# A MoE decoder layer on one core: the last stage gets a buffer for every tile's rows and moves the norm's products from GpSimd to VectorE

## The chip, the cores and the metric

The kernel runs on one core of one Trainium2 chip. The metric is device time in microseconds (us) for one execution of the whole program. Times before are the median of three runs; the profile is one more execution, recorded by the hardware profiler. Engines are TensorE (PE), VectorE (DVE), ScalarE (ACT), GpSimd (POOL) and SyncE (SP), which issues most of the transfers.

## The reference

One step of a hybrid decoder layer for 512 prompt tokens and 8 sample tokens (T = 520, D = 1024). The input is projected, three token mixers run (an SSD, an HGRN2 and a dilated attention), their outputs are merged and projected, and a first layer norm gives x1. A mixture of experts follows, 4 of 32 experts for each token, and a second residual with its norm. The change lies in the tail of the last two:

```
y = sum over the 4 chosen experts of gate[token, k] * (act_k @ w2[e_k] + b2[e_k])
x = layernorm(ALPHA * x1 + y) * ln2_g + ln2_b          # ALPHA = 2 ** 0.25, all f32
```

## The kernel before

The program is a sequence of stages with a barrier between them: load of x, the three mixers with the input projection running beside them, merge, output projection with the first norm, routing, the experts, and last `combine`. The experts write each chosen row, act_k @ w2[e_k] without the bias b2, to `ybuf` in device memory, four rows of 1024 floats for each token, one after the other.

`combine` is the stage that is changed. Tokens are cut into five tiles (`TILES`): four of 128 tokens and one of 8, the sample tokens. For each tile c, in order:

- TensorE multiplies the transposed gates `GT` by `b2` (the expert biases), two matmuls of 512 columns, into one of four pairs of PSUM banks (L2649).
- VectorE forms ALPHA * x1 + that product (L2659), then adds the four chosen rows, each times its gate (four instructions at L2663). Each instruction waits for the one before it.
- The layer norm's parts follow (class `LayerNorm`, which the output projection uses too): `statistics` on VectorE (L2163 twice, L2165, L2167), `root` on ScalarE (the square root, L2180), `factors` on VectorE (L2173, L2175), `scale` on ScalarE (L2185, one pass over the tile), and `finish` on GpSimd (the product with the gain at L2190, the sum with the shift at L2192, 128x1024 each, in place).
- SyncE stores the tile (L2639).

All of it lies in one arena of on-chip memory, 6 slots of 4096 floats per partition: two slots for the chosen rows (a tile's 4 x 1024 floats fill one), then x1 of all five tiles, the norm's gain and shift, its statistics, and b2. SyncE issues, in this order: x1 of the four full tiles (L2626), x1 of the sample tile (L2627), b2 (L2628), gain and shift, each broadcast to 128 partitions (L2629, L2630), and the chosen rows of tiles 0 and 1 (L2622). The first five count on one semaphore, `s_ld`, and TensorE, VectorE and GpSimd wait for all five before their first instruction. The rows of tile c + 2 are issued when the last row of tile c has been added, as they use its buffer.

Tile c's `finish` on GpSimd runs while VectorE works on tile c + 1.

Of the kernel before, what the change touches and what calls it, by code (L numbers as in the profile page):

```python
# [8 lines left out]
ALU = mybir.AluOpType  # L9
# [4 lines left out]
D = 1024  # L14
KT = D // 128
TP = 512
TS = 8
T = TP + TS
NC = TP // 128
# [7 lines left out]
NE, TOPK, FF = 32, 4, 1024  # L27
# [16 lines left out]
SLOT = 4096  # L44
# [20 lines left out]
def linker(eng, sem):  # L65

    count = [0]

    def link(ins):
        count[0] += 1  # L70
        ins.then_inc(sem, 1)
        eng.wait_ge(sem, count[0])
    return link
# [12 lines left out]
class Mem:  # L86
# [68 lines left out]

    def combine_memory(self, ctx):

        self.arena = self.sb(ctx, "combine_arena", [128, 6 * SLOT])

    def slot(self, i):  # L160
        return self.arena[:, i * SLOT:(i + 1) * SLOT]
# [1749 lines left out]
TILES = [(c * 128, 128) for c in range(NC)] + [(TP, TS)]  # L1911
NT = len(TILES)
# [232 lines left out]
class LayerNorm:  # L2145
# [41 lines left out]
    def finish(self, pool, c):  # L2187
        x, bn, R = self.tile(c)
        pool.wait_ge(self.s_xn, c + 1)
        pool.tensor_tensor(x, x, self.gain[0:R], ALU.mult).then_inc(self.s_g, 1)  # L2190
        pool.wait_ge(self.s_g, c + 1)
        pool.tensor_tensor(x, x, self.shift[0:R], ALU.add).then_inc(self.s_n, 1)  # L2192
# [412 lines left out]
def combine(nc, m, t, o, x1d, ybuf, gates, GT):  # L2605

    with ExitStack() as ctx:  # L2607
        st = Stage(nc, ctx, "f")
        rows = [m.slot(i).rearrange("p (k d) -> p k d", k=TOPK) for i in range(2)]
        x1 = m.arena[:, 2 * SLOT:2 * SLOT + NT * D].rearrange("p (c d) -> p c d", c=NT)  # L2610
        lng, lnb = m.slot(4)[:, 0:D], m.slot(4)[:, D:2 * D]
        bn = m.slot(4)[:, 2 * D:2 * D + 64]
        b2 = m.slot(5)[0:NE, 0:D]
        s_ld, s_mm, s_v, s_out, s_r = (st.sem(n) for n in ("ld", "mm", "v", "out", "r"))
        norm = LayerNorm(st, bn, lng, lnb, x1)
        s_n = norm.s_n
        s_rows = [st.sem(f"rows{i}") for i in range(2)]
        block = ctx.enter_context(nc.Block())

        def load_rows(sp, c):  # L2620
            a, R = TILES[c]
            sp.dma_start(rows[c % 2][0:R], ybuf[TOPK * a:TOPK * (a + R)].rearrange("(q k) d -> q k d", k=TOPK)).then_inc(s_rows[c % 2], 16)  # L2622

        @block.sync
        def _(sp):
            sp.dma_start(x1[:, 0:NC, :], x1d[0:TP].rearrange("(c p) d -> p c d", p=128)).then_inc(s_ld, 16)  # L2626
            sp.dma_start(x1[0:TS, NC, :], x1d[TP:T]).then_inc(s_ld, 16)  # L2627
            sp.dma_start(b2, t["moe_b2"][0]).then_inc(s_ld, 16)  # L2628
            sp.dma_start(lng, t["ln2_g"][0].partition_broadcast(128)).then_inc(s_ld, 16)  # L2629
            sp.dma_start(lnb, t["ln2_b"][0].partition_broadcast(128)).then_inc(s_ld, 16)  # L2630
            for c in range(2):
                load_rows(sp, c)
            for c, (a, R) in enumerate(TILES):
                if c + 2 < NT:
                    sp.wait_ge(s_r, c + 1)
                    load_rows(sp, c + 2)
                sp.wait_ge(s_n, c + 1)
                dst = o["y_p"][0, a:a + R] if c < NC else o["y_s"][:, 0, :]
                sp.dma_start(dst, x1[0:R, c, :]).then_inc(s_out, 16)  # L2639
            sp.wait_ge(s_out, 16 * NT)  # L2640

        @block.tensor
        def _(pe):
            pe.wait_ge(s_ld, 80)
            for c, (a, R) in enumerate(TILES):
                if c >= 4:
                    pe.wait_ge(s_r, c - 3)
                for h in range(2):
                    last = pe.matmul(m.bank[0:R, 2 * (c % 4) + h, :], GT[:, a:a + R], b2[:, h * 512:(h + 1) * 512], start=True, stop=True)  # L2649
                last.then_inc(s_mm, 1)  # L2650

        @block.vector
        def _(dve):
            link = linker(dve, s_v)
            dve.wait_ge(s_ld, 80)
            for c, (a, R) in enumerate(TILES):
                x = x1[0:R, c, :]
                dve.wait_ge(s_mm, c + 1)
                link(dve.scalar_tensor_tensor(x.rearrange("p (h n) -> p h n", h=2), x.rearrange("p (h n) -> p h n", h=2), ALPHA,  # L2659
                                              m.bank[0:R, 2 * (c % 4):2 * (c % 4) + 2, :], ALU.mult, ALU.add))  # L2660
                dve.wait_ge(s_rows[c % 2], 16 * (c // 2 + 1))
                for k in range(TOPK):
                    ins = dve.scalar_tensor_tensor(x, rows[c % 2][0:R, k, :], gates[0:R, c, k:k + 1], x, ALU.mult, ALU.add)  # L2663
                    if k < TOPK - 1:
                        link(ins)
                ins.then_inc(s_r, 1)
                dve.wait_ge(s_r, c + 1)
                norm.statistics(dve, c)
                norm.factors(dve, c)

        @block.scalar
        def _(act):
            for c in range(NT):
                norm.root(act, c)
                norm.scale(act, c)

        @block.gpsimd
        def _(pool):
            pool.wait_ge(s_ld, 80)
            for c in range(NT):  # L2680
                norm.finish(pool, c)


def decoder_layer(nc, t, o):
    with ExitStack() as ctx:
# [30 lines left out]
        with ExitStack() as last:  # L2716
            m.combine_memory(last)
            combine(nc, m, t, o, x1d, ybuf, gates, GT)
# [60 lines left out]
```

## Time and profile before

| what | value |
|---|---|
| median of three runs | 2816.98 us (2813.73 to 2824.76) |
| profiled execution, its own time | 2808.66 us |
| profiled execution, span from first to last instruction | 2807.0 us |
| stage `combine`, from its first transfer issue to the end of the span | 2723.07 to 2807.0 us |
| mean granted TensorE clock over the span | 0.888 of full speed |
| instructions | 35407 |

The profile's page gives busy times of each engine over the whole span. Since the diff touches only the last stage, the views used below are cut to it: the chain of waits (what released each step, back from the last instruction), the timeline, busy time by windows, groups by line, and transfers. All times in them are in us from the span's start unless marked ns.

### The profile page before, as it was taken

Reading aid. Unit: us, or ns where it says so; the run is one execution under the profiler, and the core shown is the slowest. Engines: PE = TensorE matmul, PEld = TensorE weight load, DVE = VectorE, ACT = ScalarE, POOL = GpSimd, SP = SyncE. Lnnn points to the kernel's source line nnn. Section 1 sums busy time; section 2 is a strip of 40 time slices with the busy share of each in tenths; the row PEclk is TensorE's granted clock in tenths of the full one; section 3 lists DMA queues with packets and bytes.
Section 4 is the critical chain, followed back from the end, with each engine's and each line's share of the span. In section 5 each row is a group of like instructions: output and inputs, shape, how many; then the busy total and the mean of one; then the engine's idle time right before and its main releaser. Section 6 shows DMA issues by size and latency. Waiting matters only on the chain. (4 is left out here: it accounts for less than half of the span.)

```text
span 2807.0 us, 35407 instructions
## 1 busy us (share of the span) xinstructions
PE 2311.5 (82%) x13331; PEld 2014.9 (72%) x13331; DVE 1811.3 (65%) x1721; ACT 1357.0 (48%) x1283; POOL 332.6 (12%) x224
## 2 busy tenths in 40 slices
PE   6988887658768697758873999999999999999962
PEld 6988786658666597658852777777777877777750
DVE  2117543627755154445435888988889888888848
ACT  2115444253242255123312677777777777777741
POOL 0000102004300000010123011110111111111104
PEclk8889998879886799769976999999999999999985
DMA  3213225642145543354233899999999999999953
GB/s 109 65 39 100 69 80 162 202 133 72 32 128 161 156 126 114 136 197 138 76 122 128 306 370 369 368 376 370 378 374 375 370 367 369 372 369 368 372 217 133
DMA packets 288394, 615.25 MB, mean 219 GB/s; under 512 B 25876, under 2 KB 181952, under 8 KB 254572
## 3 DMA queue, kind: packets, MB, share of 16 engines
q1 hardware_dynamic: 254972, 554.68, 54.9%
q0 software_dynamic: 12112, 34.30, 3.2%
q10 hardware_dynamic: 21216, 24.95, 2.5%
q8 instruction: 67, 1.10, 0.2%
q14 instruction: 27, 0.22, 0.0%
HBM read 549.86 MB, written 66.64 MB: 220 GB/s over the span
## 5 line engine op out<-in xcount | busy, mean ns | idle before, releaser
L2514 DVE TENSOR_TENSOR ew_lo<-ew_raw,ew_hi 128x2048 fp32r<-128x2048 f32 x384 | 874.7, 2289 | 142.3 <-ACT ew_hi L2563 141.3
L2563 ACT CAST ew_hi<-ew_raw 128x2048 fp32r<-128x2048 f32 x384 | 732.8, 1916 | 288.4 <-PE bank L2466 223.2
L362 PE MATMUL bank<-x_hi,p_hi 128*128 128x256 f32 (+1 forms) x1184 | 370.7, 313 | 124.7 <-DVE p_lo L340 59.0
L362 PE MATMUL bank<-x_lo,p_hi 128*128 128x256 f32 (+1 forms) x1184 | 356.6, 301 | 0.0
L362 PE MATMUL bank<-x_hi,p_lo 128*128 128x256 f32 (+1 forms) x1184 | 355.0, 300 | 0.0
L362 PEld LDWEIGHTS bank<-x_hi,p_hi 128*128 128x128 f32 x1184 | 248.0, 209 | 145.2 <-issue 66.5
L2466 PE MATMUL bank<-ew_hi,ex_hi 128*128 128x512 f32 x1024 | 279.5, 395 | 0.4 <-DVE ex_lo L2519 0.4
L2466 PE MATMUL bank<-ew_hi,ex_lo 128*128 128x512 f32 x1024 | 275.4, 391 | 0.0
L2466 PE MATMUL bank<-ew_lo,ex_hi 128*128 128x512 f32 x1024 | 273.7, 389 | 0.0
L362 PEld LDWEIGHTS bank<-x_lo,p_hi 128*128 128x128 f32 x1184 | 247.9, 209 | 2.1 <-issue 2.1
L362 PEld LDWEIGHTS bank<-x_hi,p_lo 128*128 128x128 f32 x1184 | 246.1, 208 | 0.0
L2466 PEld LDWEIGHTS bank<-ew_hi,ex_hi 128*128 128x128 f32 x1024 | 190.7, 189 | 50.8 <-issue 6.5
L387 ACT COPY p_out<-bank 128x256 f32<-128x256 f32 (+1 forms) x140 | 51.8, 371 | 362.6 <-PE bank L362 357.8
L2466 PEld LDWEIGHTS bank<-ew_hi,ex_lo 128*128 128x128 f32 x1024 | 193.4, 189 | 40.7
L2466 PEld LDWEIGHTS bank<-ew_lo,ex_hi 128*128 128x128 f32 x1024 | 192.5, 188 | 40.1
L340 DVE TENSOR_TENSOR p_lo<-p_raw,p_hi 128x1024 fp32r<-128x1024 f32 x74 | 96.9, 1311 | 171.3 <-ACT p_hi L336 170.6
L2475 PE MATMUL bank<-ew_hi,act_hi 128*128 128x512 f32 x512 | 161.4, 397 | 2.6 <-DVE act_lo L2533 2.6
L2475 PE MATMUL bank<-ew_hi,act_lo 128*128 128x512 f32 x512 | 158.4, 391 | 0.0
L2475 PE MATMUL bank<-ew_lo,act_hi 128*128 128x512 f32 x512 | 158.4, 391 | 0.0
L2424 POOL DMA_INDIRECT choice_out<-ysb,moe_small x32 | 48.6, 1518 | 605.3 <-ACT ysb L2581 605.3
L336 ACT CAST p_hi<-p_raw 128x1024 fp32r<-128x1024 f32 x74 | 77.7, 1050 | 71.6 <-DMA p_raw<-in_w_in 71.6
L2475 PEld LDWEIGHTS bank<-ew_hi,act_lo 128*128 128x128 f32 x512 | 96.6, 189 | 20.4
(485 smaller groups left out, 3915.1 us busy)
## 6 DMA issues: line engine op xcount, KB each, us to landing
ew_raw<-in_moe_w SPq DMA_DIRECT2D x384, 1024.0 KB, 7.1
p_raw<-in_w_in SPq DMA_DIRECT2D x74, 512.0 KB
columns<-p_out ACTq DMA_DIRECT2D x74, 260.0 KB, 2.1
pa_w_raw<-in_w_in SPq DMA_DIRECT2D x10, 1024.0 KB
combine_arena<-choice_out SPq DMA_DIRECT2D x4, 2048.0 KB, 13.2
mg_gate<-columns SPq DMA_DIRECT2D x24, 260.0 KB, 4.2
cs_kv<-in_cache_kv_w SPq DMA_DIRECT2D x3, 2048.0 KB, 14.3
rows<-p_rows ACTq DMA_DIRECT2D x20, 256.0 KB, 2.3
```

Of the source, the lines that this page charges most:

```text
L336: act.copy(self.m.p_hi[:, i % 2], self.m.p_raw[:, i % 2]).then_inc(self.s_hi, 1)
L340: dve.tensor_tensor(self.m.p_lo[:, i % 2], self.m.p_raw[:, i % 2], self.m.p_hi[:, i % 2].bitcast(F32), ALU.subtract)\
L362: last = pe.matmul(out[:, 0:b - a], w[:, i % 2, k, :], x[:, k, a:b], start=(k == 0 and j == 0), stop=(k == KT - 1 and j == 2))
L387: act.copy(m.p_out[:, i % 3, a:b], out[:, 0:b - a]).then_inc(self.s_ev, 1)
L2424: pool.indirect_dma_start(out=ybuf, out_offset=bass.IndirectOffsetOnAxis(ap=irow, axis=0), in_=ysb[:], in_offset=None)\
L2466: last = pe.matmul(m.bank[:, n, :], x[:, k, :], w[:, p % RING, n * 512:(n + 1) * 512], start=False, stop=(k == KT - 1 and w is m.w_lo))
L2475: last = pe.matmul(m.bank[:, 4 + n, :], a[:, 2 * h + f, :], w[:, p % RING, c:c + 512], start=(h == 0 and f == 0 and a is m.act_hi and w is ...
L2514: dve.tensor_tensor(m.w_lo[:, p % RING, :], m.raw[:, p % RAW, :], m.w_hi[:, p % RING, :].bitcast(F32), ALU.subtract).then_inc(s_lo, 1)
L2563: act.copy(m.w_hi[:, p % RING, :], m.raw[:, p % RAW, :]).then_inc(s_hi, 1)
```

## The change

The arena grows from 6 to 8 slots, so that each of the five tiles has its own buffer for the chosen rows. All loads are issued at once, without a wait between them: b2 first, then for each tile its x1 and its rows; gain and shift follow the rows of tile 0. b2, the gains, each tile's x1 and each tile's rows have their own semaphores. TensorE waits for b2 alone; VectorE waits for each tile's x1 and rows where it uses them, and for the gains once, in tile 0. The stores follow behind the loads on SyncE. `finish` no longer runs on GpSimd, which has no instruction in the stage: VectorE does the product and the sum of tile c - 1 between the statistics and the factors of tile c, and those of the last tile at the end.

```diff
--- before.py
+++ after.py
@@ -155,7 +155,7 @@
 
     def combine_memory(self, ctx):
 
-        self.arena = self.sb(ctx, "combine_arena", [128, 6 * SLOT])
+        self.arena = self.sb(ctx, "combine_arena", [128, 8 * SLOT])
 
     def slot(self, i):
         return self.arena[:, i * SLOT:(i + 1) * SLOT]
@@ -2606,34 +2606,27 @@
 
     with ExitStack() as ctx:
         st = Stage(nc, ctx, "f")
-        rows = [m.slot(i).rearrange("p (k d) -> p k d", k=TOPK) for i in range(2)]
-        x1 = m.arena[:, 2 * SLOT:2 * SLOT + NT * D].rearrange("p (c d) -> p c d", c=NT)
-        lng, lnb = m.slot(4)[:, 0:D], m.slot(4)[:, D:2 * D]
-        bn = m.slot(4)[:, 2 * D:2 * D + 64]
-        b2 = m.slot(5)[0:NE, 0:D]
-        s_ld, s_mm, s_v, s_out, s_r = (st.sem(n) for n in ("ld", "mm", "v", "out", "r"))
+        rows = [m.slot(i).rearrange("p (k d) -> p k d", k=TOPK) for i in range(4)] + [m.slot(4).rearrange("p (k d) -> p k d", k=TOPK)]
+        x1 = m.arena[:, 5 * SLOT:5 * SLOT + NT * D].rearrange("p (c d) -> p c d", c=NT)
+        rest = m.arena[:, 5 * SLOT + NT * D:8 * SLOT]
+        lng, lnb, bn, b2 = rest[:, 0:D], rest[:, D:2 * D], rest[:, 2 * D:2 * D + 64], rest[0:NE, 2 * D + 64:3 * D + 64]
+        s_b2, s_gain, s_mm, s_v, s_out, s_r = (st.sem(n) for n in ("b2", "gain", "mm", "v", "out", "r"))
         norm = LayerNorm(st, bn, lng, lnb, x1)
         s_n = norm.s_n
-        s_rows = [st.sem(f"rows{i}") for i in range(2)]
+        s_x1, s_rows = ([st.sem(f"{n}{i}") for i in range(NT)] for n in ("x1_", "rows"))
+        own = range(TOPK)
         block = ctx.enter_context(nc.Block())
-
-        def load_rows(sp, c):
-            a, R = TILES[c]
-            sp.dma_start(rows[c % 2][0:R], ybuf[TOPK * a:TOPK * (a + R)].rearrange("(q k) d -> q k d", k=TOPK)).then_inc(s_rows[c % 2], 16)
 
         @block.sync
         def _(sp):
-            sp.dma_start(x1[:, 0:NC, :], x1d[0:TP].rearrange("(c p) d -> p c d", p=128)).then_inc(s_ld, 16)
-            sp.dma_start(x1[0:TS, NC, :], x1d[TP:T]).then_inc(s_ld, 16)
-            sp.dma_start(b2, t["moe_b2"][0]).then_inc(s_ld, 16)
-            sp.dma_start(lng, t["ln2_g"][0].partition_broadcast(128)).then_inc(s_ld, 16)
-            sp.dma_start(lnb, t["ln2_b"][0].partition_broadcast(128)).then_inc(s_ld, 16)
-            for c in range(2):
-                load_rows(sp, c)
+            sp.dma_start(b2, t["moe_b2"][0]).then_inc(s_b2, 16)
             for c, (a, R) in enumerate(TILES):
-                if c + 2 < NT:
-                    sp.wait_ge(s_r, c + 1)
-                    load_rows(sp, c + 2)
+                sp.dma_start(x1[0:R, c, :], x1d[a:a + R]).then_inc(s_x1[c], 16)
+                sp.dma_start(rows[c][0:R], ybuf[TOPK * a:TOPK * (a + R)].rearrange("(q k) d -> q k d", k=TOPK)).then_inc(s_rows[c], 16)
+                if c == 0:
+                    sp.dma_start(lng, t["ln2_g"][0].partition_broadcast(128)).then_inc(s_gain, 16)
+                    sp.dma_start(lnb, t["ln2_b"][0].partition_broadcast(128)).then_inc(s_gain, 16)
+            for c, (a, R) in enumerate(TILES):
                 sp.wait_ge(s_n, c + 1)
                 dst = o["y_p"][0, a:a + R] if c < NC else o["y_s"][:, 0, :]
                 sp.dma_start(dst, x1[0:R, c, :]).then_inc(s_out, 16)
@@ -2641,7 +2634,7 @@
 
         @block.tensor
         def _(pe):
-            pe.wait_ge(s_ld, 80)
+            pe.wait_ge(s_b2, 16)
             for c, (a, R) in enumerate(TILES):
                 if c >= 4:
                     pe.wait_ge(s_r, c - 3)
@@ -2652,33 +2645,39 @@
         @block.vector
         def _(dve):
             link = linker(dve, s_v)
-            dve.wait_ge(s_ld, 80)
+
+            def finish(c):
+                x, bn, R = norm.tile(c)
+                dve.wait_ge(norm.s_xn, c + 1)
+                dve.tensor_tensor(x, x, lng[0:R], ALU.mult).then_inc(norm.s_g, 1)
+                dve.wait_ge(norm.s_g, c + 1)
+                dve.tensor_tensor(x, x, lnb[0:R], ALU.add).then_inc(s_n, 1)
             for c, (a, R) in enumerate(TILES):
                 x = x1[0:R, c, :]
+                dve.wait_ge(s_x1[c], 16)
                 dve.wait_ge(s_mm, c + 1)
                 link(dve.scalar_tensor_tensor(x.rearrange("p (h n) -> p h n", h=2), x.rearrange("p (h n) -> p h n", h=2), ALPHA,
                                               m.bank[0:R, 2 * (c % 4):2 * (c % 4) + 2, :], ALU.mult, ALU.add))
-                dve.wait_ge(s_rows[c % 2], 16 * (c // 2 + 1))
-                for k in range(TOPK):
-                    ins = dve.scalar_tensor_tensor(x, rows[c % 2][0:R, k, :], gates[0:R, c, k:k + 1], x, ALU.mult, ALU.add)
-                    if k < TOPK - 1:
+                dve.wait_ge(s_rows[c], 16)
+                for k in own:
+                    ins = dve.scalar_tensor_tensor(x, rows[c][0:R, k, :], gates[0:R, c, k:k + 1], x, ALU.mult, ALU.add)
+                    if k < own[-1]:
                         link(ins)
                 ins.then_inc(s_r, 1)
                 dve.wait_ge(s_r, c + 1)
                 norm.statistics(dve, c)
+                if c == 0:
+                    dve.wait_ge(s_gain, 32)
+                else:
+                    finish(c - 1)
                 norm.factors(dve, c)
+            finish(NT - 1)
 
         @block.scalar
         def _(act):
             for c in range(NT):
                 norm.root(act, c)
                 norm.scale(act, c)
-
-        @block.gpsimd
-        def _(pool):
-            pool.wait_ge(s_ld, 80)
-            for c in range(NT):
-                norm.finish(pool, c)
 
 
 def decoder_layer(nc, t, o):
```

## Rows read from the trace of the kernel before

**Rows 1.** The page, its first line.
```profile
span 2807.0 us, 35407 instructions
```
**Rows 2.** Windows, last stage: length; busy (instructions) of PE, PEld, DVE, ACT, POOL; clock, DMA, GB/s.
```profile
2723.00:2807.00 84.00, 17.52 (x20) 5.50 (x20) 57.13 (x55) 8.49 (x11) 30.53 (x10) 0.50 0.44 166
```
**Rows 3.** Chain of waits, the front of the stage: start, us, what.
```profile
2723.07 0.37 SPq L2626
...
2724.81 9.61 DMA combine_arena<-in_ln_b
...
2734.46 3.79 PE bank L2649 x4
...
2738.35 1.23 DVE combine_arena L2659
```
**Rows 4.** Chain of waits, tile 1 to the start of tile 2.
```profile
2747.20 1.22 DVE combine_arena L2659
...
2749.77 3.26 DVE combine_arena L2663
...
2756.33 1.29 DVE combine_arena L2663
...
2759.21 0.17 DVE combine_arena L2167
...
2759.64 0.17 DVE combine_arena L2173
...
2759.96 1.22 DVE combine_arena L2659
```
**Rows 5.** Chain of waits, tile 4 and the end.
```profile
2786.72 1.28 DVE combine_arena L2663
...
2795.89 1.28 DVE combine_arena L2163 x2
...
2797.60 0.21 ACT combine_arena L2180
...
2797.84 0.16 DVE combine_arena L2173
...
2798.26 1.25 ACT combine_arena L2185
...
2801.94 2.36 POOLq L2607
```
**Rows 6.** Timeline, instructions merged: start, us, engine, line, count, [idle before, releaser].
```profile
2739.61 5.25 DVE L2663 SCALAR_TENSOR_TENSOR combine_arena<-combine_arena,work 128x1024 f32<-128x1024 f32 x4
...
2748.45 9.17 DVE L2663 SCALAR_TENSOR_TENSOR combine_arena<-combine_arena,work 128x1024 f32<-128x1024 f32 x4
2748.72 3.21 POOL L2190 TENSOR_TENSOR combine_arena<-combine_arena 128x1024 f32<-128x1024 f32 x1 [31.55 <-ACT combine_arena L2185]
...
2752.01 3.21 POOL L2192 TENSOR_TENSOR combine_arena<-combine_arena 128x1024 f32<-128x1024 f32 x1
...
2804.33 0.30 SPq L2639 DMA_DIRECT2D out_y_s<-combine_arena  x1
```
**Rows 7.** Groups by line and form, an earlier stage: busy us, mean ns, idle before.
```profile
L1421 DVE TENSOR_TENSOR b_b<-b_b,work 128x1024 f32<-128x1024 f32 x4 | 4.9, 1224 | 0.1
```
**Rows 8.** Windows, loads of the stage; columns as in rows 2.
```profile
2724.00:2726.70 2.70, 0.00 (x0) 0.00 (x0) 0.00 (x0) 0.37 (x1) 0.00 (x0) 0.50 0.90 250
2726.00:2730.00 4.00, 0.00 (x0) 0.00 (x0) 0.00 (x0) 0.00 (x0) 0.00 (x0) 0.50 1.03 422
2734.00:2744.00 10.00, 9.54 (x11) 3.81 (x12) 5.51 (x5) 0.00 (x0) 0.00 (x0) 0.50 0.92 393
```
**Rows 9.** Line L2622, loads of chosen rows: ns min/median/max, starts; us to landing.
```profile
L2622 SPq DMA_DIRECT2D combine_arena<-choice_out x5: 285/320/472, 2725.4 to 2770.4; - x5
...
DMA to landing us min/median/max: 8.2/13.2/18.3
```
**Rows 10.** Line L2607, SyncE's branch after its last store's wait.
```profile
L2607 SPq COMPARE_BRANCH  x1: 38/38/38, 2806.1 to 2806.1; - x1
```

## The prediction

> **What bounds the kernel now.** I read the page first: a span of 2807.0 us [rows 1]. The diff touches only the last stage, so I next asked for the busy time of each engine in that stage alone. It runs from 2723 to the end, 84 us or 3% of the span; VectorE (DVE) works for 57.1 us of it, GpSimd (POOL) for 30.5, ScalarE for 8.5, and TensorE runs at a granted clock of 0.50 (the 1.2 GHz level) [rows 2]. The whole stage could thus not give more than 3%, and everything before it stays as it is.
>
> Then the chain of waits, in three pieces. At the front [rows 3] the reader is to see that nothing computes until 2734.46: TensorE waits for the semaphore that all five first loads share, and the last of those is the norm's shift row, of no use to TensorE. Tile 0's four matmul pieces take 3.79 us, DVE's first operation 1.23, and the first of the chosen rows is added at 2739.61.
>
> In the middle [rows 4] the chain never leaves DVE but for ScalarE's short square root. From one L2659 to the next, a tile takes 2759.96 - 2747.20 = 12.76 us. Of the four row additions the first and the last take 1.3 us (the last is shown), the second and third 3.25 (the second is shown). The timeline tells why [rows 6]. Tile 0's four additions, with POOL idle, take 5.25 us; tile 1's run from 2748.45 to 2757.62, 9.17 us, and POOL's two operations lie over them, from 2748.72 to 2751.93 and from 2752.01 to 2755.22. DVE's second addition ends at 2753.03, 1.1 us after POOL's first ended, and POOL's second ends 2.2 us after that: they take turns, each waiting for the whole instruction of the other. POOL's work is thus not off the path: it costs each of tiles 1 to 4 9.17 - 5.25 = 3.92 us on DVE.
>
> At the end [rows 5] tile 4 (8 rows, as long as the full tiles) goes through DVE, ScalarE 1.25 us, then POOL twice (the second is shown, 2.36 us), and ends there at 2804.30. Its store is issued at 2804.33 and the span ends 2.7 us after POOL [rows 6].
>
> **The change, part by part.**
>
> *The front.* The b2 load now goes first and has its own semaphore; then x1 of tile 0, its chosen rows, the two gain loads, then x1 and rows of each later tile. Bytes, from the shapes: b2 0.131 MB, x1 of a tile 0.524, a tile's rows 2.097, the gains 1.049 together. The queue moved 250 GB/s in its first 2.7 us, then 422, and 393 GB/s over the ten microseconds in which it carried mostly rows [rows 8]. b2 and the first x1 are 0.655 MB; 250 GB/s by 2.7 us is 0.675, so they are through at 2726.7. The first rows follow in 2.097/0.393 = 5.3 us, at 2732.0; with 0.4 us until DVE sees them I take 2732.4. Early bound: 422 GB/s and no delay, 2731.7. Late bound: a rows load issued alone took 8.2 us from issue to landing [rows 9]; from an issue near 2723.9, with 0.655 MB ahead at 422 GB/s (1.55), 2733.7. TensorE is no limit: a small transfer needs about 1.8 us (the last store, 2804.33 to 2806.1 [rows 6, 10]), so b2 is there by about 2725.5, the pieces end by 2729.3, L2659 by 2730.6. If b2 came 1.8 us later, that cover would be gone and every further microsecond would count.
>
> Tile 1's rows can start when DVE is through with tile 0, 2748.45 - 2739.61 = 8.84 us after its rows began, at 2741.2; and when they have landed: gains, x1 and rows are 3.67 MB, 9.3 us at 393 GB/s, at 2741.7. The loads win by half a microsecond: 2741.7 instead of 2748.45, a gain of 6.75 (bounds 5.5 and 7.9). After that a tile's loads (2.62 MB, 6.7 us) are quicker than DVE and land ahead of it, 5 us to spare at tile 2. The gain rows land near 2735 and tile 0 asks for them near 2739.4, so that wait costs nothing.
>
> A rule of the Trainium skill speaks against cutting the x1 load into five: "DMA: Bandwidth & Descriptors", Anatomy of one DMA, gives each transfer about 2.0 us of fixed time, and its section Rules for kernel authors wants 1 MiB or more per transfer. Were that time paid in sequence, the sum would be the third rival's, below. By the rows it isn't: five loads, 3.31 MB, took 11.4 us from first issue to the last landing [rows 3].
>
> *The periods.* POOL's two operations go, and with them the 3.92 us per tile. DVE gets two products per tile. The price is in the trace: the same form, 128x1024 f32 in place with a second SBUF operand, took 1.224 us on DVE [rows 7]; with two gaps of 0.02, 2.49 for both. The other bound is the row addition's 1.29, 0.13 more per tile; the 3.25 us form I exclude, as POOL has no work left. The products of tile c-1 stand between the statistics and the factors of tile c. The square root that DVE waited for (from 2759.38, the end of L2167, to 2759.64, 0.26 us [rows 4]) then runs under them. What is queued behind them, the factors and ScalarE's scaling of tile c, comes 2.5 us later, but DVE asks for that scaled tile only a period later. The period is 12.76 - 3.92 - 0.26 + 2.49 = 11.07 us, 1.69 less, and the rows of tiles 1 to 4 are three periods apart: 5.1 us.
>
> *The end.* Tile 4's rows begin at 2741.7 + 33.2 = 2774.9. Additions 5.25, statistics 1.73 (as 2795.89 to 2797.60), products of tile 3 2.49, factors 0.42 (2797.84 to 2798.26), ScalarE and its handover 1.31, two products 2.47: 13.7, so DVE ends at 2788.6. Before, from 2786.72 to 2804.30 was 17.6 [rows 5]: 3.9 less. Here 3.92 of lock and 2.2 of slow POOL operations go, 0.26 of the root too, and 2.49 for tile 3's products come in front.
>
> *What costs nothing.* SP's stores now stand behind all loads on its queue, but 11.8 MB are through by about 2754, and the first store is wanted near 2750. Even 4 us late only the output waits. The store of tile 3 is issued near 2784.4; 0.5 MB at 393 GB/s after 1.8 us is done by 2787.6, before the last store is issued. The larger arena exists in this stage only. TensorE needs a bank back only at tile 4.
>
> *The sum.* 6.75 + 5.1 + 3.9 = 15.7 us. The profiled execution: span 2807.0 to 2791.3, time 2808.66 to 2793.0. That execution lay 8.3 us under the median of the three runs; I take the saving from the median: 2816.98 - 15.7 = **2801.3**. The bounds of front and products (10 by 0.065) make it 13.7 to 17.
>
> **The rivals.**
>
> *First, the turn-taking isn't what slows the additions.* Were it the stores or something else in the stage, 3.92 us would stay in four tiles: 15.7 - 15.7 = 0, 2817. Against it: tile 0, with POOL idle, has no slow addition, and every other tile has exactly two, each ending 1.1 us after a POOL operation. Its chance is 4 in 100.
>
> *Second, the other side: the queue serves all loads at once.* With thirteen loads outstanding, the first rows would land with the last. 11.83 MB at 393 GB/s from 2724.3 is 2754.4; tile 1's rows would begin at 2763.2, 14.8 us later than before; less 9.0 for periods and end, the kernel would be 5.8 us slower, 2822.8. It turns slower where the first rows land after 2748.6. Against it: two rows loads issued back to back from 2725.4 landed 13.2 and 18.3 us after issue [rows 9], so one came whole before the other. For it: never were more than seven outstanding here. Its chance is 6 in 100.
>
> *Third, every load pays its fixed time alone.* 1.8 us for each, plus bytes at 393 GB/s. Three loads to the first rows: 5.4 + 7.0, at 2735.5. Four more to the second: 7.2 + 9.3, at 2752.0, 3.5 us later than before. Later tiles take 3.6 + 6.7 = 10.3, under the period. 9.0 - 3.5 leaves 5.5 saved, 2811.5. The skill's rule above would give a little less still. Against it: the five first loads would have taken 9.0 + 8.4 = 17.4 us, and took 11.4. Its chance is 9 in 100.
>
> *Fourth, half of the front is lost* to a slow beginning of the queue, or to b2 landing 4 us late behind the traffic that follows it: 12.3 us saved, 2804.7. Its chance is 9 in 100.
>
> **How the numbers follow.** My forecast has 72 in 100. Half a per cent, 14.1 us, is about what a measurement of this kernel can tell from no change; the three runs of before differ by 11 us, so the sum lies only just past the bound. By its bounds and some 4 us of such scatter in a difference of medians, the forecast falls past 14.1 us in about 7 cases of 10, 0.51. The fourth rival adds 0.03, the others next to nothing, and some 0.02 I leave for more saved in places that I can't see: faster 0.56. Slower by as much needs the second rival and scatter: 0.03. The rest, 0.41, is within the bound. Forecast with scatter: 2795 to 2808; up to 2812 the third rival is in: 2795 to 2812.
>
> **What would show it.** In the profile after: no POOL in the stage; L2649 near 2725.5; the first addition 2731.7 to 2733.7 and tile 1's near 2741.7; all additions at 1.3 us; two products of 1.2 us per tile on DVE; 11.1 us from tile to tile; the last product's end near 2788.6. The prediction is wrong if additions stay at 3.25 us, if rows of tile 0 land after 2736, if products take clearly more than 1.3 us, or if the loads of tile 2 or 3 come after DVE.

## The result and the profile after

Ten runs of the changed kernel beside ten of the kernel before: 2797.9 us median (2789.9 to 2809.58) against 2819.99 (2813.03 to 2824.76), a ratio of 0.9929 with a 95% interval of 0.9909 to 0.9949. That is 22.1 us less by the medians, and 14 to 26 by the interval: faster by over half a per cent, in a range of 2795 to 2812.

The profiled execution of the kernel after shows none of it at first sight. Its time is 2809.58, its span 2807.9, longer than the span of before [rows 1]. So the stage has to be looked at by itself. Below is the chain of waits of the kernel after at the front of the stage (start, us, what; SPq are SyncE's issues).

```profile
2740.43 0.33 SPq L2622
...
2743.59 15.48 DMA combine_arena<-choice_out
```

The stage now begins at 2740.43, where it began at 2723.07 before [rows 3]: this execution came to it 17.4 us later. Counted from that first issue, tile 1's first addition starts at 2759.16 - 2740.43 = 18.7 us, as its rows land; before it was 2748.45 - 2723.07 = 25.4 [rows 3, 6]. The timeline of the kernel after (start, us, engine, line, operation, count, idle before and its releaser) shows the rest:

```profile
2742.84 17.52 PE L2642 MATMUL bank<-combine_arena,GT 32*128 32x512 f32 x20 [11.25 <-DMA combine_arena<-in_moe_b]
...
2746.73 1.22 DVE L2659 SCALAR_TENSOR_TENSOR combine_arena<-combine_arena,bank 128x1024 f32<-128x1024 f32 x1 [25.96 <-PE bank L2642]
...
2749.95 5.25 DVE L2663 SCALAR_TENSOR_TENSOR combine_arena<-combine_arena,work 128x1024 f32<-128x1024 f32 x4 [1.99 <-DMA combine_arena<-choice_out]
...
2759.16 5.24 DVE L2663 SCALAR_TENSOR_TENSOR combine_arena<-combine_arena,work 128x1024 f32<-128x1024 f32 x4 [0.34 <-DMA combine_arena<-choice_out]
...
2766.01 0.15 DVE L2167 TENSOR_SCALAR combine_arena<-combine_arena 128x1 f32<-128x1 f32 x1
2766.08 1.22 DVE L2652 TENSOR_TENSOR combine_arena<-combine_arena 128x1024 f32<-128x1024 f32 x1
...
2767.32 1.22 DVE L2654 TENSOR_TENSOR combine_arena<-combine_arena 128x1024 f32<-128x1024 f32 x1
2768.47 0.15 DVE L2173 RECIPROCAL combine_arena<-combine_arena 128x1 f32<-128x1 f32 x1
...
2770.03 5.25 DVE L2663 SCALAR_TENSOR_TENSOR combine_arena<-combine_arena,work 128x1024 f32<-128x1024 f32 x4
...
2791.77 5.20 DVE L2663 SCALAR_TENSOR_TENSOR combine_arena<-combine_arena,work 8x1024 f32<-8x1024 f32 x4
...
2803.93 1.21 DVE L2654 TENSOR_TENSOR combine_arena<-combine_arena 8x1024 f32<-8x1024 f32 x1
```

TensorE waits for b2 alone and starts 2.4 us after its issue. VectorE waits for the first rows (1.99 us idle) and once more, 0.34 us, for tile 1's; after that it waits for no load. Every four additions take 5.2 us; tile 1's took 9.17 with GpSimd beside them [rows 6]. Two products of 1.22 us stand in each period. From 2759.16 to 2770.03 a period is 10.87 us, 12.76 before [rows 4]. The last product ends at 2805.14, so the stage up to there takes 64.7 us. Before it was 2804.30 - 2723.07 = 81.2 [rows 3, 5]. The stage saves **16.5 us**, and 15.7 was forecast.

The 17.4 us by which the profiled execution came late lie ahead of the stage, in code that is the same in both. So must the other 5.6 us of the medians, if the stage took as long in the runs that were not profiled. Here are windows over the experts stage, first of the kernel before and then of the kernel after (length, busy time and instructions of PE, PEld, DVE, ACT, POOL, granted clock, DMA share, GB/s):

```profile
2500.00:2600.00 100.00, 98.19 (x451) 80.06 (x450) 90.30 (x49) 73.45 (x48) 12.38 (x10) 1.00 0.95 366
```

```profile
2500.00:2600.00 100.00, 92.99 (x413) 76.00 (x413) 84.61 (x46) 67.41 (x43) 13.24 (x10) 0.97 0.90 351
2580.00:2600.00 20.00, 14.81 (x57) 12.02 (x56) 13.66 (x9) 9.61 (x6) 3.34 (x2) 0.83 0.69 264
```

In the second, TensorE did 413 matmuls instead of 451 in the same 100 us, and in the last twenty of them it was granted 0.83 of the full clock and was busy for 14.8 us. Such places differ between executions of the same kernel too: e7 below is the kernel after once more, and its profile has 429 matmuls in the same 100 us and a granted clock of 1.00 in the last twenty. e7 also tests whether the change has a part in them.

### The profile page after: what moved, and what is told of

The parts are those of the page before. It is cut to its first block and busy times, and to the rows that moved or that the text cites. A ratio compares the mean times of both kernels' runs of the same rounds, so it can differ in the third digit from the quotient of the medians.

```text
span 2807.9 us, 35414 instructions
## 1 busy us (share of the span) xinstructions
PE 2323.0 (83%) x13331; PEld 2024.4 (72%) x13331; DVE 1808.8 (64%) x1731; ACT 1357.6 (48%) x1283; POOL 303.6 (11%) x214
## 5 line engine op out<-in xcount | busy, mean ns | idle before, releaser
L2466 PEld LDWEIGHTS bank<-ew_lo,ex_hi 128*128 128x128 f32 x1024 | 193.2, 189 | 40.3
L2475 PEld LDWEIGHTS bank<-ew_lo,act_hi 128*128 128x128 f32 x512 | 98.1, 192 | 21.2
## 6 DMA issues: line engine op xcount, KB each, us to landing
cs_kv<-in_cache_kv_w SPq DMA_DIRECT2D x3, 2048.0 KB, 14.4
```

Source lines behind the costliest of these rows:

```text
L2466: last = pe.matmul(m.bank[:, n, :], x[:, k, :], w[:, p % RING, n * 512:(n + 1) * 512], start=False, stop=(k == KT - 1 and w is m.w_lo))
L2475: last = pe.matmul(m.bank[:, 4 + n, :], a[:, 2 * h + f, :], w[:, p % RING, c:c + 512], start=(h == 0 and f == 0 and a is m.act_hi and w is ...
```

## The experiments

All lengths are from the stage's first transfer issue to the end of its last product, in the profile of that kernel. Such a length came out the same within 0.2 us in two profiles of the kernel after, while whole times scatter by 20 us. For the first four kernels it is therefore the measure, and their whole times (2796 to 2810 us, one run each) decide nothing.

| kernel | first addition of tile 0 / tile 1 | period | stage |
|---|---|---|---|
| before | 16.5 / 25.4 | 12.76 | 81.2 |
| after | 9.5 / 18.7 | 10.87 | 64.7 |
| e1, loads alone | 9.2 / 18.7 | 12.47, then 12.76 | 74.3 |
| e2, products alone | 16.7 / 25.5 | 10.87 | 71.5 |
| e3, x1 whole, ahead of the rows | 13.5 / 22.4 | 10.87 | 68.4 |
| e4, sums in PSUM, GpSimd's products | 9.8 / 19.8 | 8.88 | 60.1 |
| e5, and last products on VectorE | 9.8 / 20.1 | 8.88 | 58.1 |
| e6, and rows in halves | 7.4 / 16.2 | 8.88 | 54.2 |
| e7, the kernel after again | 9.5 / 18.9 | 10.88 | 64.9 |

**e1: the loads' part alone.** `finish` goes back to GpSimd.

```diff
                 norm.statistics(dve, c)
-                if c == 0:
-                    dve.wait_ge(s_gain, 32)
-                else:
-                    finish(c - 1)
                 norm.factors(dve, c)
-            finish(NT - 1)
...
+        @block.gpsimd
+        def _(pool):
+            pool.wait_ge(s_gain, 32)
+            for c in range(NT):
+                norm.finish(pool, c)
```

> The loads' part alone: own buffers, all loads at once in tile order, own semaphores; the norm's products stay on GpSimd. Lengths are counted from the stage's first transfer issue to the end of its last product: 81.2 us before, 64.7 after. If the saving is the sum of three terms (front, turn-taking, end), only the front comes: tile 1's first addition at 18.7 us as in the kernel after, then periods of 12.8 us with two additions of 3.25 us each, and the old end: 74.6 us. If the slow additions came from loads or stores and not from GpSimd, they would be gone here too, with periods near 8.9 us and a stage of about 59 us.

Measured: tile 1's first addition at 18.7 us and 74.3 in all. The front comes and, but for 0.3 us in tile 1's first period, nothing else. The timeline of this kernel, tile 2's additions beside GpSimd:

```profile
2762.28 9.16 DVE L2656 SCALAR_TENSOR_TENSOR combine_arena<-combine_arena,work 128x1024 f32<-128x1024 f32 x4
2762.47 3.29 POOL L2190 TENSOR_TENSOR combine_arena<-combine_arena 128x1024 f32<-128x1024 f32 x1 [7.51 <-ACT combine_arena L2185]
```

The additions are as slow as before although their rows had landed 6 us before (issued at 2735.14, 20.8 us to landing): neither the buffers nor the order of loads made them slow.

**e2: the products' part alone.** The kernel before, with `finish` on VectorE and the block of GpSimd taken out.

```diff
+            def finish(c):
+                x, bn, R = norm.tile(c)
+                dve.wait_ge(norm.s_xn, c + 1)
+                dve.tensor_tensor(x, x, lng[0:R], ALU.mult).then_inc(norm.s_g, 1)
+                dve.wait_ge(norm.s_g, c + 1)
+                dve.tensor_tensor(x, x, lnb[0:R], ALU.add).then_inc(s_n, 1)
...
                 norm.statistics(dve, c)
+                if c > 0:
+                    finish(c - 1)
                 norm.factors(dve, c)
+            finish(NT - 1)
...
-        @block.gpsimd
-        def _(pool):
-            pool.wait_ge(s_ld, 80)
-            for c in range(NT):
-                norm.finish(pool, c)
```

> The products' part alone: the loads, buffers and semaphores of before; gain and shift products on VectorE between statistics and factors. Sum of terms: tile 1's first addition at 25.4 us as before, periods of 10.9 us with all additions at 1.3 us, end 13.4: 71.4 us, so that the savings of this kernel and of the loads alone (9.8 and 6.6) add up to the 16.5 of the whole change. If the slow additions had another cause than GpSimd, two per tile would stay at 3.25 us and the period would be near 15 us, the stage 85. If the two buffers held the loads back, a wait for rows would show at tile 3.

Measured: 71.5 us, 9.7 less than before, with e1's 6.9 together 16.6: the two parts add up to the whole, 16.5. Two buffers are enough for this part; no wait for rows shows at tile 2 or later. Timeline of this kernel, tiles 1 and 2:

```profile
2747.62 5.25 DVE L2670 SCALAR_TENSOR_TENSOR combine_arena<-combine_arena,work 128x1024 f32<-128x1024 f32 x4
...
2758.49 5.25 DVE L2670 SCALAR_TENSOR_TENSOR combine_arena<-combine_arena,work 128x1024 f32<-128x1024 f32 x4
```

**e3: the order of the loads.** The kernel after, with x1 whole behind b2.

```diff
             sp.dma_start(b2, t["moe_b2"][0]).then_inc(s_b2, 16)
+            sp.dma_start(x1[:, 0:NC, :], x1d[0:TP].rearrange("(c p) d -> p c d", p=128)).then_inc(s_x1[0], 16)
+            sp.dma_start(x1[0:TS, NC, :], x1d[TP:T]).then_inc(s_x1[0], 16)
             for c, (a, R) in enumerate(TILES):
-                sp.dma_start(x1[0:R, c, :], x1d[a:a + R]).then_inc(s_x1[c], 16)
...
-                dve.wait_ge(s_x1[c], 16)
+                dve.wait_ge(s_x1[0], 32)
```

> The kernel after, with x1 of all tiles loaded by two transfers behind b2 and ahead of the rows, as before. If loads on the queue are served in the order of issue at about 393 GB/s, the first rows land 1.6 MB later, 4.1 us: first addition at 13.6 us instead of 9.5, tile 1's at 22.4 instead of 18.7, stage 68.4 us. If the queue serves all loads at once, or a transfer's fixed time outweighs its bytes, the order does nothing or helps: 64.7 us or less.

Measured: first additions at 13.5 and 22.4 us, stage 68.4, each within 0.1 us of the first of the two. The rows that tell it, from its timeline: the queue's first issue, and VectorE waiting 3.68 us for the rows.

```profile
2723.35 0.33 SPq L2622 DMA_DIRECT2D combine_arena<-in_moe_b  x1
...
2736.87 5.25 DVE L2664 SCALAR_TENSOR_TENSOR combine_arena<-combine_arena,work 128x1024 f32<-128x1024 f32 x4 [3.68 <-DMA combine_arena<-choice_out]
```

3.7 us of the 6.7 that the front gained are the place of x1 in the queue. Most of the rest would be the two gains, 1.05 MB or 2.7 us at 393 GB/s, which now follow the first rows; their place wasn't tried alone. The shared semaphore by itself, in the old order of loads, can have cost little: tile 0's rows landed 13.2 us after their issue at 2725.4 [rows 9], 1.0 us before their first addition.

**e4: what the turn-taking hangs on.** e1, but a tile's sum stays through the statistics in its PSUM banks, the memory that TensorE writes its products to. ScalarE scales from there into x1, and GpSimd works as much as before.

```diff
-                x = x1[0:R, c, :]
+                acc = norm.sums(c)
...
-                link(dve.scalar_tensor_tensor(x.rearrange("p (h n) -> p h n", h=2), x.rearrange("p (h n) -> p h n", h=2), ALPHA,
-                                              m.bank[0:R, 2 * (c % 4):2 * (c % 4) + 2, :], ALU.mult, ALU.add))
+                link(dve.scalar_tensor_tensor(acc, x1[0:R, c, :].rearrange("p (h n) -> p h n", h=2), ALPHA, acc, ALU.mult, ALU.add))
                 dve.wait_ge(s_rows[c], 16)
                 for k in own:
-                    ins = dve.scalar_tensor_tensor(x, rows[c][0:R, k, :], gates[0:R, c, k:k + 1], x, ALU.mult, ALU.add)
+                    ins = dve.scalar_tensor_tensor(acc, rows[c][0:R, k, :].rearrange("p (h n) -> p h n", h=2), gates[0:R, c, k:k + 1], acc,
+                                                   ALU.mult, ALU.add)
...
+    def sums(self, c):
+        return self.bank[0:TILES[c][1], 2 * (c % 4):2 * (c % 4) + 2, :]
...
+            dve.bn_stats(bn[:, 6 * h:6 * h + 6], self.bank[0:R, 2 * (c % 4) + h, :]).then_inc(self.s_stat, 1)
...
+        act.activation(x.rearrange("p (h n) -> p h n", h=2), self.sums(c), ACT.Identity, scale=bn[:, 15:16], bias=bn[:, 14:15]).then_inc(self.s_xn, 1)
...
-                    pe.wait_ge(s_r, c - 3)
+                    pe.wait_ge(norm.s_xn, c - 3)
```

> The loads' part alone, GpSimd keeps the products, but the running sum of a tile stays in its PSUM banks: each addition reads one operand in SBUF and one in PSUM; ScalarE's scaling writes the tile to SBUF. If VectorE and GpSimd take turns because an addition with two operands in SBUF needs what GpSimd needs, the turn-taking goes although GpSimd works as much: all additions 1.3 us, period 8.9 us, GpSimd's products about 2.3 us each, stage 59 us. If any VectorE instruction must wait while GpSimd works, two additions per tile stay at 3.25 us and the stage at 74.6 us. The Trainium skill, SBUF - State Buffer, Who interferes with whom, says that a VectorE instruction with at most one SBUF input doesn't contend with GpSimd outside the two-port modes; by that it is the first.

Measured: period 8.88, stage 60.1 us. Groups by line and form of this kernel (busy us, mean ns, idle before):

```profile
L2682 DVE SCALAR_TENSOR_TENSOR bank<-combine_arena,work,bank 128x1024 f32<-128x1024 f32 x16 | 20.6, 1290 | 4.1 <-DMA combine_arena<-choice_out 3.7
...
L2190 POOL TENSOR_TENSOR combine_arena<-combine_arena 128x1024 f32<-128x1024 f32 x4 | 9.4, 2343 | 38.2 <-ACT combine_arena L2629 38.2
```

All sixteen additions of the full tiles take 1.29 us, though GpSimd runs beside those of tiles 1 to 3, and GpSimd's operations take 2.34 instead of 3.2 [rows 6]. So it isn't GpSimd's work as such that stops VectorE. An addition with one tensor operand in PSUM doesn't meet it; one with both in the arena's memory (SBUF) takes turns. That its gate, a scalar for each partition, is read from SBUF too doesn't matter. The edit moved the additions' result to PSUM as well, which e4 alone can't tell apart from the operand. The kernel before can: in its output projection VectorE's L2119 reads one operand in SBUF and one in PSUM and writes to SBUF. Its timeline, without GpSimd and inside a GpSimd product:

```profile
1383.28 0.69 DVE L2119 SCALAR_TENSOR_TENSOR norm<-norm,bank 128x512 f32<-128x512 f32 x1 [3.52 <-PE bank L2100]
...
1387.83 2.40 POOL L2190 TENSOR_TENSOR norm<-norm 128x1024 f32<-128x1024 f32 x1 [163.41 <-ACT norm L2185]
...
1388.84 0.69 DVE L2119 SCALAR_TENSOR_TENSOR norm<-norm,bank 128x512 f32<-128x512 f32 x1 [2.43 <-PE bank L2100]
```

L2119 takes 0.69 us both times, and the product 2.40, as the sum behind it does with VectorE idle (2.39). So a result in SBUF isn't what makes the two take turns; it is the second operand in SBUF. The Trainium skill, "SBUF — State Buffer", Who interferes with whom, has it so: outside the two-port modes, a VectorE instruction with at most one SBUF input doesn't contend with GpSimd, and one with two does with a GpSimd instruction that reads SBUF. The trace agrees, with 1.29 us against 3.25. The forecast of 59 was 1.1 us short, all of it in tile 1's rows, which were there at 19.8 us instead of 18.7.

**e5: the end.** e4, with tile 4's products on VectorE.

```diff
+            x, bn, R = norm.tile(NT - 1)
+            dve.wait_ge(s_gain, 32)
+            dve.wait_ge(norm.s_xn, NT)
+            dve.wait_ge(s_n, NT - 1)
+            link(dve.tensor_tensor(x, x, lng[0:R], ALU.mult))
+            dve.tensor_tensor(x, x, lnb[0:R], ALU.add).then_inc(s_n, 1)
...
-            for c in range(NT):
+            for c in range(NC):
                 norm.finish(pool, c)
```

> The kernel with the sums in PSUM, in which GpSimd keeps the products of tiles 0 to 3 and VectorE does those of tile 4, after GpSimd has finished. If an operation that ends the stage costs its own length, the end is shorter by 2 times 2.33 less 2 times 1.22, 2.2 us: stage 57.9 us against 60.1, and 6.8 us less than the kernel after; against before 23 us less, a ratio near 0.992. If VectorE's products with two operands in SBUF still meet GpSimd's of tile 3, the end is 2 to 4 us longer than that.

Measured: 58.1 us; 2788.3 us median of six runs, ratio 0.9909 (0.9889 to 0.9929). From tile 1's first addition on, it is 2.3 us shorter than e4 (38.0 against 40.3); GpSimd is through with tile 3 four microseconds before VectorE's products.

**e6: the front again.** e5, with each tile's chosen rows in two transfers, and the gain and shift behind tile 1's rows instead of tile 0's.

```diff
-                sp.dma_start(rows[c][0:R], ybuf[TOPK * a:TOPK * (a + R)].rearrange("(q k) d -> q k d", k=TOPK)).then_inc(s_rows[c], 16)
-                if c == 0:
+                chosen = ybuf[TOPK * a:TOPK * (a + R)].rearrange("(q k) d -> q k d", k=TOPK)
+                for h in range(2):
+                    sp.dma_start(rows[c][0:R, 2 * h:2 * h + 2, :], chosen[:, 2 * h:2 * h + 2, :]).then_inc(s_rows[2 * c + h], 16)
+                if c == 1:
                     sp.dma_start(lng, t["ln2_g"][0].partition_broadcast(128)).then_inc(s_gain, 16)
```

> As the one before, with each tile's chosen rows loaded in two halves of two rows, each with its own semaphore, and the two gain loads put behind tile 1's rows. If the front is set by bytes in order of issue (first rows at 9.5 us after 2.75 MB), the first half lands 2.7 us earlier, tile 0's additions begin near 7 us, wait once for the second half, and tile 1's begin near 16 us instead of 18.7 to 19.8: stage 54 us, 3 to 4 less than the one before and 27 less than before, a ratio near 0.990. If every transfer's own fixed time counts, the ten smaller transfers make the front later: 59 us or more.

Measured: 54.2 us; 2787.57 us median of six runs, ratio 0.9901 (0.9876 to 0.9925). Its timeline at the front:

```profile
2729.72 0.33 SPq L2649 DMA_DIRECT2D combine_arena<-in_moe_b  x1
...
2735.82 1.23 DVE L2681 SCALAR_TENSOR_TENSOR bank<-combine_arena,bank 128x1024 f32<-128x1024 f32 x1 [25.76 <-PE bank L2671]
...
2737.08 5.26 DVE L2685 SCALAR_TENSOR_TENSOR bank<-combine_arena,work,bank 128x1024 f32<-128x1024 f32 x4
```

The additions no longer wait for rows, not even for the second half, where the expectation had one wait. What ends last ahead of them is now TensorE (25.76 us idle, released by L2671), which was slack in the kernel after. By the medians e5 and e6 can't be told apart; the 3.9 us between them show only in the stage. Both beat the kernel after in the same series (2801.96, next), by 13.7 and 14.4 us where the stage gives 6.8 and 10.7. Where the rest comes from was not traced.

**e7: the kernel after again,** unchanged.

> The kernel after, unchanged, beside new runs of before. The stage took 16.5 us less in the two profiles, the medians of ten runs say 22.1. If the rest is scatter of the stages ahead, the stage is again 64.7 us within half a microsecond, whatever the run's time, and the difference of medians comes out elsewhere, between 12 and 22 us. If the change does something to an earlier stage as well, the difference of medians stays at 22 us or more.

Measured: stage 64.9 us; 2801.96 us median of six runs against 2814.78 of eleven, 12.8 us less, ratio 0.9944 (0.9924 to 0.9963). The stage repeats, and the difference of medians fell from 22.1 to 12.8 us. Both intervals hold the stage's 16.5 us (a ratio of 0.9941). So the excess of the first series didn't come again, as scatter of the stages ahead would have it, and nothing shows that the change reaches them. What starts a loss of clock like the one above wasn't tried and stays open.

## Why the prediction was right

- **Front, 6.75 us forecast, 6.7 measured.** First additions were forecast at 9.3 and 18.6 us after the first issue (2732.4 and 2741.7 less 2723.07), and came at 9.5 and 18.7. Bytes in the order of issue at 393 GB/s were the right model; e3 moved 1.6 MB ahead of the rows and got 4.0 us later. Of the rivals, the queue that serves all loads at once would have left e3 where it was, and the one in which each load pays its fixed time alone would have put tile 1's rows 3.5 us later than before, where they came 6.7 earlier. In e6 even ten smaller transfers made the front earlier: tile 0's additions began 2.4 us before e5's. (For tile 1 the gains had moved as well.) The fourth rival, a slow beginning, didn't come: TensorE started 2.4 us after b2's issue. The section of the Trainium skill that the prediction cites for 2.0 us of fixed time, Anatomy of one DMA in "DMA: Bandwidth & Descriptors", has that figure for transfers that GpSimd issues; the loads here are SyncE's.
- **Periods, 1.69 us each forecast, 1.89 measured.** The 3.92 us of turn-taking went (e2, with GpSimd idle and nothing else changed for the additions, has them all at 1.3 us), and the first rival with it. The products cost what L1421 said, 1.22 us. The 0.2 us that the forecast missed are overlaps: L2652 begins at 2766.08, before L2167 ends at 2766.16, and the reciprocal begins under L2654. The sum counted them one after the other with gaps.
- **End, 3.9 us forecast, 4.2 measured** (17.58 to 13.37), mostly by the same overlap.
- **The sum** was 15.7 and the stage gave 16.5. The median differs from the forecast 2801.3 by 3.4 us in the first series and by 0.7 in the second. That the second is so close is luck: its difference of medians is 2.9 us less than the sum, and its kernel before was 2.2 us faster than the 2816.98 that the forecast started from. That the sum lies only just past half a per cent was right as well: one series shows 0.71%, the other 0.56%.
- **What the prediction didn't see** is that the turn-taking is a matter of where VectorE's two operands lie. It took the removal of GpSimd's work as the way to end it; e4 ends it with that work in place and saves 4.6 us more, since VectorE doesn't take on the products.

## What to carry to other kernels

A mostly idle engine may be a bad place for leftover work: look whether instructions of the busy engine grow longer exactly while it runs, and then either move the work, or put one operand of the busy engine's instructions in PSUM, which here was the better of the two. At the front of a stage, order the loads by first use and give each its own semaphore; one semaphore over five loads made the first matmul wait for the norm's shift, which it has no use for, though in the old order of loads that alone cost at most 1.0 us. When whole times scatter by more than the effect, compare the stage's own length in the profiles, and let the medians only confirm it.

## What the runs showed of the hardware

- VectorE and GpSimd took turns by whole instructions: 1.29 us became 3.25, and 2.34 became 3.2. With one of VectorE's two tensor operands in PSUM both ran at their own speed, with the result in PSUM (e4) and in SBUF (L2119 in the kernel before, 0.69 us beside GpSimd and without it). An addition through PSUM costs no more: 1.290 us against 1.285.
- VectorE waited for tile 1's rows in five kernels with the same loads ahead of them (after, e1, e4, e5, e7), and had them at 18.7, 18.7, 19.8, 20.1 and 18.9 us. The two late ones are the kernels with the sums in PSUM; whether that delays the transfers or it is scatter stays open.
